# Experts grouped in threes by token count, with their order computed on the chip

## The chip, the cores and the metric

The kernel runs on one core of a Trainium2 chip. The metric is the device time of one launch in microseconds; lower is better. A core has five engines with queues of their own: TensorE (PE, matmuls; its weight loads are PEld), VectorE (DVE), ScalarE (ACT), GpSimd (POOL) and SyncE (SP, which here issues most DMAs). They meet through semaphores.

## The reference, cut to what matters

Two transformer layers over 256 tokens of 1024 features. Layer 0 mixes tokens by attention and a state-space scan, layer 1 by long convolutions (Hyena). Both end in a mixture of experts, and that alone is touched:

```python
scores = sigmoid(xf @ router_w)                       # 256 tokens, 64 experts
_, idx = top_k(scores + router_b, 6)
wts = sel / sum(sel) * 2.5
# for each expert e, over the tokens that chose it:
hid = silu(xb @ w_gate[e]) * (xb @ w_up[e])           # 1024 -> 256
ys  = (hid @ w_down[e]) * w                           # 256 -> 1024
routed = sum of ys at each token
shared = (silu(xf @ sh_gate) * (xf @ sh_up)) @ sh_down
return routed + shared
```

All is fp32. A token chooses 6 experts, so 1536 rows spread over 64 experts, 24 each on average. The counts of the reference's inputs, computed from it: at most 54 in layer 0 and 55 in layer 1; without the first four experts, the 21st largest count is 28 in layer 0 and 27 in layer 1.

## The kernel before, in words

Each layer's mixture has a setup and a loop.

The loop (`moe_pe`, L1013 to L1049, and its counterparts on the other engines) runs over 32 pairs of experts. The two experts of a pair have 64 slots each: rows 0 to 63 and 64 to 127 of a tile of 128 gathered tokens. An iteration n does, in TensorE's order: the first four of eight gate/up steps (`gate_up_half`, L925), the eight turns of the next pair's gathered rows (`turn_rows`), the last four steps, 18 of 24 bf16 matmuls that add the previous pair's result to its tokens (`to_tokens`, three bf16 parts by eight column blocks), two turns of the hidden rows, the other six matmuls to tokens, and the down projection (four steps). A gate/up or down step is one fp32 matmul per expert with 512 moving columns. The two write different halves of the partitions of one PSUM bank, so each uses one half of TensorE's columns:

```python
for g in range(2):
    rows = slice(g * S, (g + 1) * S)
    last = mm(ps[rows, GU, :], xgT[:, n % 2, k, rows], gate_up(slot_of(2 * n + g), k), ...)
```

Almost all matmuls go through one helper, `mm` (L617), so the profile has them under one line. An fp32 matmul appears as two instructions of each kind, called passes here. TensorE waits for the weights of both experts, for the turned rows, and for VectorE and ScalarE at each hand-over. The end of a down projection is signalled by `dn_mm`; VectorE's CAST of L1782 follows it at once, so its start marks the end of an iteration's down projection.

The weights of one expert are 3 MB (128 partitions of 24 KB) and lie in a ring of six slots. SP issues the loads in the order of the experts (`moe_loads`): experts 0 to 3 long before the loop, the shared expert into slot 1, expert 4 once all tables are written, expert 5 once the shared expert's down projection is done, and from 6 on two at a time after each `dn_mm`. So two pairs can be loaded or loading behind the one in work. Slot 0 first serves as scratch memory for the routing (`rtb`), which is why expert 4 waits.

The setup turns the router's scores into tables. VectorE finds the six best of each token (L1679 to L1700, ending with `route`), the weights (L1700 to L1704), and the weights' bf16 parts. TensorE counts with triangular matrices which place each token has in its expert (`pos_mm`). VectorE compares places with slot numbers (`one_hots`, eight sets of eight experts), TensorE multiplies that with token numbers and weights (`find_tokens`), and VectorE writes the results as gather indices, token numbers and weights (`tables`, in two parts, `idx_ready`). Between these, TensorE works on the shared expert. GpSimd gathers each pair's rows by an indirect DMA, three buffers deep. If an expert has more than 64 tokens, an overflow pass runs over all experts; no count here reaches it.

In the first half of the kernel (L728 to L800) stand some narrow matmuls that the prediction reads: `head_sum` (L745 to L747) writes 32 partitions at 32q, and `estimates` (L737 to L742) writes 64 partitions at 0 or 64. L760 to L764 run eight head sums and then `estimates(1)`; L790 to L794 run head sums and then `estimates(4)`.

## Time and profile before

| | |
|---|---|
| three runs | 1539.96, 1542.95, 1543.36 us (median 1542.95) |
| the profiled execution | span 1539.0 us from its first to its last instruction |
| TensorE busy | 1445.2 us, 94% |
| VectorE, ScalarE, GpSimd busy | 44%, 21%, 9% |
| moved by DMA | 515.22 MB, mean 335 GB/s |

Of the profiled execution its span is what is given; the fastest run is 1.0 us and the median 4.0 us above it. A busy TensorE is not one at its peak: the ends of matmuls are modelled, so that short waits between them can vanish; starts, and the starts of weight loads, are measured.

### The profile page before, as it was taken

How to read it: one execution, taken by the hardware profiler on the slowest of the kernel's cores; microseconds unless marked ns; L12 is line 12 of the kernel's file. 1: busy time of each engine (PE TensorE's matmuls, PEld its weight loads, DVE VectorE, ACT ScalarE, POOL GpSimd, SP SyncE). 2: the span in 40 equal slices, each digit the busy share in tenths (PEclk: the TensorE clock that was granted, in tenths of full speed). 3: DMA queues.
4: the chain of work that ended last, by engine and by line, in shares of the span. 5: the costliest groups of instructions: out<-in, count | busy, mean ns of one | idle time of the engine just before them, and what ended most of it. 6: DMA issues, size and time to landing. Idle time of an engine off the chain costs nothing.

```text
span 1539.0 us, 19857 instructions
## 1 busy us (share of the span) xinstructions
PE 1445.2 (94%) x8292; PEld 762.5 (50%) x8292; DVE 678.5 (44%) x1112; ACT 324.0 (21%) x535; POOL 143.7 (9%) x242
## 2 busy tenths in 40 slices
PE   4998788999999999999997999999999999999996
PEld 1444236764444444444445776874444444444443
DVE  5997642353333232333234688463233332323233
ACT  2235331401111111111112114021111111111111
POOL 0000780010000000000000000001000000000000
PEclk9998889899999999999997999999999999999998
DMA  9672954849999999999985770749999999999991
GB/s 379 234 164 69 226 212 196 327 192 416 429 425 429 427 427 427 426 426 424 425 357 172 300 284 41 317 147 389 428 425 427 428 427 425 428 426 424 425 396 46
DMA packets 52010, 515.22 MB, mean 335 GB/s; under 512 B 14604, under 2 KB 21516, under 8 KB 27916
## 3 DMA queue, kind: packets, MB, share of 16 engines
q1 hardware_dynamic: 42156, 499.18, 80.3%
q0 software_dynamic: 9216, 12.61, 2.3%
q10 hardware_dynamic: 544, 2.10, 0.3%
q8 instruction: 69, 1.13, 0.3%
q14 instruction: 25, 0.20, 0.0%
HBM read 530.13 MB, written 4.69 MB: 348 GB/s over the span
## 4 chain that ended last, share of the span: by engine, by line
PE 89%; DVE 4%; DMA 4%; issue 2%; ACT 1%; SPq 0%; DVEq 0%; ACTq 0%
PE ps L617 82%; PE ps L923 4%; DMA arena<-in_ada_w 3%; PE ps L364 2%; ACT arena L1189 1%; DMA arena<-in_w_shared 1%; SPq L408 0%; PE ps L662 0%; PE ps L870 0%; DVE arena L1620 0%; DVE arena L1621 0%; DVE arena L1644 0%; ACT L1189 0%; DVE arena L1638 0%; DVE arena L1618 0%
## 5 line engine op out<-in xcount | busy, mean ns | idle before, releaser
L617 PE MATMUL ps<-arena 128*64 128x512 f32 (+12 forms) x7316 | 1340.1, 444 | 72.3 <-ACT arena L1189 31.5
L617 PEld LDWEIGHTS ps<-arena 128*64 128x64 f32 (+7 forms) x7316 | 684.3, 140 | 717.8 <-issue 589.3
L1189 ACT ACTIVATE arena<-ps 128x512 f32<-128x512 f32 (+7 forms) x317 | 171.9, 542 | 917.7 <-PE ps L617 735.4
L1189 ACT ACTIVATE arena<-arena 128x1024 bf16<-128x1024 f32 (+8 forms) x158 | 114.8, 745 | 199.8 <-DVE arena L1784 88.8
L1782 DVE CAST arena<-ps 128x512 bf16<-128x512 f32 x64 | 44.3, 692 | 244.9 <-PE ps L617 244.9
L1774 DVE SCALAR_TENSOR_TENSOR arena<-arena,ps 128x256 f32<-128x256 f32 x64 | 30.8, 481 | 211.7 <-ACT arena L1189 211.7
L591 POOL TENSOR_TENSOR arena<-arena 128x1 f32<-128x1 f32 x62 | 12.3, 198 | 1087.7 <-PE ps L923 710.9
L1762 DVE TENSOR_TENSOR arena<-arena 128x1024 bf16<-128x1024 f32 x64 | 78.5, 1226 | 71.9 <-ACT arena L1189 71.9
L1784 DVE TENSOR_TENSOR arena<-ps,arena 128x1024 f32<-128x1024 f32 x64 | 78.4, 1224 | 2.2
L923 PE MATMUL ps<-arena 128*128 128x128 f32 x512 | 76.8, 273 | 0.0
L585 POOL DMA_INDIRECT arena<-h_scr,arena x64 | 64.9, 1014 | 48.7 <-POOL arena L591 47.0
L1778 DVE COPY arena<-ps 128x256 f32<-128x256 f32 x64 | 27.2, 425 | 94.6 <-PE ps L923 94.6
L923 PEld LDWEIGHTS ps<-arena 128*128 128x128 f32 x512 | 60.2, 141 | 0.0
L1758 DVE COPY arena<-ps 128x512 f32<-128x512 f32 x64 | 44.3, 692 | 27.8 <-PE ps L923 25.9
L364 PE MATMUL ps<-arena 128*24 128x512 f32 x256 | 36.5, 671 | 7.7 <-DMA arena<-in_ada_w 7.7
L1189 ACT ACT_TABLE_LOAD x15 | 19.2, 1283 | 67.9 <-PE ps L903 25.0
L1638 DVE TENSOR_REDUCE arena<-ps 128x1 f32<-128x512 f32 x16 | 11.1, 692 | 26.8 <-PE ps L617 26.6
L1768 DVE TENSOR_SCALAR arena<-arena 128x256 bf16<-128x256 f32 x64 | 22.3, 348 | 0.1
L1894 DVE SCALAR_TENSOR_TENSOR arena<-arena 128x512 f32<-128x512 f32 x28 | 21.1, 752 | 1.9 <-DMA arena<-in_ada_w 0.9
L1189 ACT ACTIVATE arena<-ps,arena 128x512 f32<-128x512 f32 (+3 forms) x29 | 17.0, 585 | 15.7 <-PE ps L617 14.8
L1721 DVE TENSOR_TENSOR arena<-arena 128x512 bf16<-128x512 f32 x32 | 19.8, 688 | 0.1
L364 PEld LDWEIGHTS ps<-arena 128*24 128x24 f32 x256 | 6.5, 107 | 26.9 <-issue 14.3
(198 smaller groups left out, 433.3 us busy)
## 6 DMA issues: line engine op xcount, KB each, us to landing
arena<-in_w_experts SPq DMA_DIRECT2D x128, 3072.0 KB, 22.8
arena<-in_ada_w SPq DMA_DIRECT2D x40, 1024.0 KB, 6.1
arena<-in_hy_w_in SPq DMA_DIRECT2D x6, 2048.0 KB, 9.9
arena<-in_ada_w SPq DMA_DIRECT2D x4, 2048.0 KB, 22.7
arena<-in_w_shared SPq DMA_DIRECT2D x2, 3072.0 KB, 11.3
arena<-in_hy_w_out SPq DMA_DIRECT2D x1, 4096.0 KB, 12.4
arena<-in_w_in SPq DMA_DIRECT2D x1, 2048.0 KB, 36.6
arena<-k_scr SPq DMA_DIRECT2D x16, 128.0 KB, 12.3
```

What stands on the lines that cost most here:

```text
L364: last = pe.matmul(ps[32 * k:32 * k + 2 * GROUP, 7, :], scz[:, 4 * half + k, a:a + 2 * GROUP], ada_half(i, half)[:, k], start=i == first a ...
L585: pool.indirect_dma_start(out, None, scr["h_scr"], bass.IndirectOffsetOnAxis(index, 0), bounds_check=L - 1, oob_is_err=False).then_inc(sem ...
L617: return pe.matmul(out, lhsT, rhs, start=start, stop=stop, skip_group_check=skip)
L923: return mm(out, in_, one, True, True) if first else pe.transpose(out, in_, one)
L1189: return act.activation(out, in_, func, **kw)
L1758: dve.tensor_copy(xgT[:, n % 2, 4:8].rearrange("p k t -> p (k t)"), ps[:, DN + 1, :]).then_inc(sem("xt_dve"), 1)
L1762: tt(yb[:, 2], yr, yb[:, 1], SU).then_inc(sem("y_dve"), 1)
L1768: ts(oh[:, n % 2], mcst("iota", 0, L), tokf[:, n:n + 1], None, ALU.is_equal).then_inc(sem("oh_ready"), 1)
L1774: stt(hh, sg, wtab[:, n:n + 1], ps[:, GU, FF:2 * FF], M, M).then_inc(sem("h_done"), 1)
L1778: dve.tensor_copy(hT2.rearrange("p f t -> p (f t)"), ps[:, HT, 0:2 * P]).then_inc(sem("hT_ready"), 1)
L1782: ch(dve.tensor_copy(yb[:, 0, 0:512], ps[:, DN, :]))
L1784: tt(yr, ps[:, DN:DN + 2, :].rearrange("p b n -> p (b n)"), yb[:, 0], SU).then_inc(sem("y_dve"), 1)
```

## The change

Experts 0 to 3 stay two pairs with 64 slots each. The other 60 are sorted on the chip by their token counts, largest first. The 20 largest get the 64-slot place of one of 20 groups, and each group takes two of the remaining 40 with 32 slots each: rows 0 to 63, 64 to 95 and 96 to 127 of the tile. So the loop has 22 iterations in place of 32, and a step of one of the 20 has three matmuls. SP reads each expert's number from memory and loads by it; three loads follow each `dn_mm` where two did. The expert in slot 0 is loaded in two parts, the first once the order is known. The ordering needs, per layer, eight small VectorE operations, two transposes, one matmul for the list of numbers and two that move the tables' columns into the new order; the overflow test needs six more operations and a matmul. The one-hot sets are six of four groups. The diff, cut to its core:

```diff
...
-S = 64
-NP = NE // 2
+S, HALF = 64, 32
+STATIC = 4
+PAIRS = STATIC // 2
+NG = PAIRS + (NE - STATIC) // 3
+BIG = STATIC + NG - PAIRS
 FIRST, GROUP = 4, 12
 SECOND, FILL_AT, LATER = 9, 11, 16
 CTAB_STEPS = 24
...
+
+
+def columns_of(n):
+
+    if n < PAIRS:
+        return [(2 * n, slice(0, S)), (2 * n + 1, slice(S, 2 * S))]
+    c = STATIC + 3 * (n - PAIRS)
+    return [(c, slice(0, S)), (c + 1, slice(S, S + HALF)), (c + 2, slice(S + HALF, 2 * S))]
+
...
+        unsorted = tiles(rtb + 24 * NE, 2, P)
+        unsorted_t = tiles(rtb + 28 * NE, 2, P)
+        sorting = at(rtb + 32 * NE, P)
+        loads, ahead = at(rtb + 34 * NE, NE), at(rtb + 35 * NE, NE)
+        rank_at = at(rtb + 37 * NE, NE)
+        own, rank, count, extent, crowded = (at(rtb + 38 * NE + i, 1) for i in range(5))
...
-            return 16 * (li * len(range(e % RING, NE, RING)) + e // RING + 1)
+            parts = li + 1 if e % RING == STATIC else 0
+            return 16 * (li * len(range(e % RING, NE, RING)) + e // RING + 1 + parts)
...
+
+                def expert_at(c):
+                    return sp.value_load(order[0:1, c:c + 1], min_val=0, max_val=NE - 1)
+                sp.wait_ge(sem("tables_ready"), 3 * li + 1)
+                e = expert_at(STATIC)
+                load(wring[:, slot_of(STATIC), RTB:], A["w_experts"][li, e][:, RTB:], f"w_slot{slot_of(STATIC)}")
+                sp.wait_ge(sem("tables_ready"), 3 * (li + 1))
+                load(wring[:, slot_of(STATIC), 0:RTB], A["w_experts"][li, e][:, 0:RTB], f"w_slot{slot_of(STATIC)}")
+                for c in range(STATIC + 1, NE):
+                    e = expert_at(c)
+                    if slot_of(c) == SHARED and c < RING:
+                        sp.wait_ge(sem("sh_down"), li + 1)
+                    else:
+                        sp.wait_ge(sem("dn_mm"), li * NG + group_of(c - RING) + 1)
+                    load(wring[:, slot_of(c)], A["w_experts"][li, e], f"w_slot{slot_of(c)}")
                 if li == 0:
+                    sp.wait_ge(sem("dn_mm"), NG - 1)
                     for n in range(3):
-                        sp.wait_ge(sem("dn_mm"), min(NP - 2 + n, NP - 1))
                         load(hyw[:, n], A["hy_w_in"][HYP[n]], f"hyw_in{n}")
...
-                for n in range(NP):
+                stand("tables_ready", 3 * li + 2)
+                for n in range(NG):
                     if n == GD - 1:
-                        stand("idx_ready", 2 * li + 2)
...
-                        for g in range(2):
-                            rows = slice(g * S, (g + 1) * S)
-                            last = mm(ps[rows, GU, :], xgT[:, n % 2, k, rows], gate_up(slot_of(2 * n + g), k), k == 0, k == KD - 1)
+                        for c, rows in columns_of(n):
+                            last = mm(ps[rows, GU, :], xgT[:, n % 2, k, rows], gate_up(slot_of(c), k), k == 0, k == KD - 1)
...
+                    for n in range(SG * q, min(SG * (q + 1), NG)):
...
-                            last = mm(ps[:, 2 if q == 0 else 1, 2 * NR * n:2 * NR * (n + 1)], selg[:, q % 2, t, a:a + 2].rearrange("p e s -> p (e s)"),
-                                      rparts[:, t, 2 * n:2 * n + 2].rearrange("p e c -> p (e c)"), t == 0, t == 1, skip=True)
+                            last = mm(table_of(n)[:, 0:NR * m], selg[:, q % 2, t, n % SG], rparts[:, t, c:c + m].rearrange("p e c -> p (e c)"), t == 0, t == 1, skip=True)
...
+                shared_gate_up(1, range(0, 4))
+                pe.wait_ge(sem("route"), 4 * li + 2)
+                for t in range(2):
+                    last = pe.transpose(ps[:, 3, t * P:(t + 1) * P], unsorted[:, t], ident)
+                last.then_inc(sem("hrow_mm"), 1)
+                shared_gate_up(1, range(4, KD)).then_inc(sem("sh_gu"), 1)
+                pe.wait_ge(sem("route"), 4 * li + 3)
+                mm(ps[0:1, 2, 2 * P:2 * P + NE], mcst("tok", 0, 1), sorting[:, 0:NE], True, True)
+                pe.wait_ge(sem("route_copied"), 6 * (li + 1))
+                for t in range(2):
+                    last = mm(ps[:, 2, t * P:(t + 1) * P], unsorted_t[:, t], sorting, True, True)
+                last.then_inc(sem("route_mm"), 1)
                 shared_gate_up(2)
+                shared_gate_up(3).then_inc(sem("sh_gu"), 1)
                 find_tokens(0)
...
                 find_tokens(1)
...
+                mm(ps[0:1, 0, 3 * NE:4 * NE], extent, ident[:, 0:NE], True, True).then_inc(sem("route_mm"), 1)
...
+                for k in range(NSETS - 2, KD):
+                    last = shared_down(k)
...
+                    for half in range(2):
                         for f in range(2):
-                            for g in range(2):
-                                rows = slice(g * S, (g + 1) * S)
-                                last = mm(ps[rows, DN + c, :], hT2[:, f, rows], w_down(slot_of(2 * n + g), f, c), f == 0, f == 1)
...
+                ch(dve.tensor_copy(rank_at[:, 0:STATIC], mcst("iota", 0, STATIC)))
+                placed = rank_at[:, STATIC:].rearrange("p (g m) -> p g m", m=3)
+                ch(dve.tensor_copy(placed[:, :, 0], mcst("iota", STATIC, BIG - STATIC)))
+                for m in range(2):
+                    ch(dve.tensor_copy(placed[:, :, 1 + m], mcst("iota", BIG, NE - BIG).rearrange("p (g m) -> p g m", m=2)[:, :, m]))
+                ch(ts(iota_last, mcst("iota_more", 2 * S, S), float(S), None, AD))
...
-                ch(tt(rt[:, :, :, 1], w_, over_experts(need), M))
...
+                ch(stt(unsorted[:, :, 0:NE], ps[:, 0, 0:2 * NE].rearrange("p (t e) -> p t e", t=2), 1.0, gt, AD, M))
+                ch.then(ts(unsorted[:, :, 0:NE], unsorted[:, :, 0:NE], -1.0, None, AD), "route")
+
+                counts = ps[:, 0, 2 * NE:3 * NE]
+                ch(stt(loads, counts, float(NE), mcst("iota"), M, SU))
+                ch(ts(loads[:, 0:STATIC], mcst("iota", 0, STATIC), -1.0, 1e6, M, AD))
+                ch(tt(ahead, loads, folded, M))
+                ch(dve.tensor_reduce(own, ahead, AX.X, AD))
+                ch(ts(ahead, loads, own, None, ALU.is_gt))
+                ch(dve.tensor_reduce(rank, ahead, AX.X, AD))
+                for h in range(2):
+                    rows = slice(h * NE, (h + 1) * NE)
+                    ins = ts(sorting[rows, h * NE:(h + 1) * NE], rank_at[rows], rank[rows], None, ALU.is_equal)
+                    ch(ins) if h == 0 else ch.then(ins, "route")
 
...
+                ch.then(ts(order, ps[0:1, 2, 2 * P:2 * P + NE], -1.0, None, AD), "tables_ready")
+                by_rank = ps[:, 2, 0:2 * P].rearrange("p (t n) -> p t n", t=2)
+                ch(dve.tensor_copy(pos, by_rank[:, :, 0:NE]))
+                ch(dve.tensor_copy(rt[:, :, :, 1], by_rank[:, :, NE:]))
...
-                ch(stt(pos, ps[:, 0, 0:2 * NE].rearrange("p (t e) -> p t e", t=2), 1.0, gt, AD, M))
-                ch(ts(pos, pos, -1.0, None, AD))
...
+                def one_hots(q):
+                    a, b = max(SG * q, PAIRS), min(SG * (q + 1), NG)
...
+                    c, n, g = columns_of(a)[0][0], b - a, a % SG
+                    of_groups = pos[:, :, c:c + 3 * n].rearrange("p t (g m) -> p t g m", m=3)
+                    ch(tt(selg[:, q % 2, :, g:g + n, 0:S], mcst("iota").unsqueeze(1).unsqueeze(1).broadcast_to([P, 2, n, S]),
+                          of_groups[:, :, :, 0].unsqueeze(3).broadcast_to([P, 2, n, S]), ALU.is_equal))
...
+                        ins = tt(selg[:, q % 2, t, g:g + n, S:].rearrange("p g (h s) -> p g h s", h=2), mcst("iota", 0, HALF).unsqueeze(1).unsqueeze(1).broadcast_to([P, n, 2, HALF]),
+                                 of_groups[:, t, :, 1:3].unsqueeze(3).broadcast_to([P, n, 2, HALF]), ALU.is_equal)
+                        ch(ins) if t == 0 else ch.then(ins, "sel_ready")
...
+                def tables(a, b, done):
...
+                    ch(dve.tensor_reduce(wtab[0:S, a:b], tab[0:S, :, 1:NR], AX.X, AD))
+                    ch(dve.tensor_reduce(wtab[S:S + HALF, a:b], tab[S:S + HALF, :, NR + 1:2 * NR], AX.X, AD))
+                    if a < PAIRS:
+                        ch(dve.tensor_reduce(wtab[S + HALF:, a:PAIRS], tab[S + HALF:, 0:PAIRS - a, NR + 1:2 * NR], AX.X, AD))
+                    t = max(a, PAIRS)
+                    ch.then(dve.tensor_reduce(wtab[S + HALF:, t:b], tab[S + HALF:, t - a:, 2 * NR + 1:3 * NR], AX.X, AD), done)
...
+                one_hots(0)
+                one_hots(1)
+                ch(tt(ahead, counts, folded, M))
+                ch(dve.tensor_reduce(count, ahead, AX.X, AD))
+                ch(ts(extent, rank, float(BIG), float(HALF), ALU.is_ge, M))
+                ch(ts(crowded, count, float(HALF), None, ALU.is_gt))
+                ch(tt(extent, extent, crowded, M))
+                ch.then(tt(extent, extent, count, AD), "route")
...
+                one_hots(2)
...
+                ch(dve.tensor_reduce(need[0:1, 0:1], ps[0:1, 0, 3 * NE:4 * NE], AX.X, ALU.max))
+                ch(dve.tensor_copy(flags[:, li:li + 1], need[0:1, 0:1]))
...
+                for t in range(2):
+                    ch(ts(shift[:, t], small[:, t], float(HALF), float(HALF), ALU.is_ge, M))
+                    ch(tt(small[:, t], small[:, t], shift[:, t], AD))
+                dve.wait_ge(sem("tab_mm"), NSETS * (li + 1))
+                tables(SG, NG, "tables_ready")
...
```

## Rows read from the trace of the kernel before

**Rows 1.** The page: busy time, slices, queues, chain, DMA issues (KB each, us to landing).

```profile
PE 1445.2 (94%) x8292; PEld 762.5 (50%) x8292; DVE 678.5 (44%) x1112; ACT 324.0 (21%) x535; POOL 143.7 (9%) x242
...
PE   4998788999999999999997999999999999999996
...
DMA  9672954849999999999985770749999999999991
...
q0 software_dynamic: 9216, 12.61, 2.3%
...
PE 89%; DVE 4%; DMA 4%; issue 2%; ACT 1%; SPq 0%; DVEq 0%; ACTq 0%
...
arena<-in_w_experts SPq DMA_DIRECT2D x128, 3072.0 KB, 22.8
```

**Rows 2.** Busy time by windows, one row each; the last columns are PEclk, DMA share, GB/s.

```profile
355.00:575.00 220.00, 220.00 (x1242) 100.82 (x1241) 74.57 (x104) 39.16 (x59) 17.80 (x30) 1.00 1.01 427
580.00:760.00 180.00, 174.93 (x969) 80.06 (x967) 59.13 (x82) 31.22 (x47) 13.17 (x23) 1.00 1.01 426
...
820.00:838.00 18.00, 13.22 (x52) 11.40 (x51) 8.61 (x22) 6.72 (x17) 0.00 (x0) 0.59 0.54 171
```

**Rows 3.** The bf16 copy after each down projection (L1782), first half, second half of the span.

```profile
L1782 DVE CAST arena<-ps x32: 691/691/692, 345.1 to 812.4; 128x512 bf16<-128x512 f32 x32
...
L1782 DVE CAST arena<-ps x32: 691/692/693, 1055.7 to 1522.0; 128x512 bf16<-128x512 f32 x32
```

**Rows 4.** The chain, from 512 and from 603 us: start us, us, what.

```profile
513.26 5.89 PE ps L617 x36
...
528.12 5.89 PE ps L617 x36
...
604.42 5.89 PE ps L617 x36
...
619.74 5.89 PE ps L617 x36
```

**Rows 5.** Timeline of weight loads, from 528 us: start, us, what, count, idle before.

```profile
528.05 0.20 PEld L617 LDWEIGHTS ps<-arena 128*64 128x64 f32 x4 [0.17 <-issue]
528.53 0.14 PEld L617 LDWEIGHTS ps<-arena 128*64 128x64 f32 x2 [0.29 <-issue]
...
531.64 2.18 PEld L617 LDWEIGHTS ps<-arena 128*128 128x128 bf16 x20 [0.81 <-issue]
```

**Rows 6.** L617 from 119.1 to 119.6 us (ns min/median/max), and weight loads after it.

```profile
L617 PE MATMUL ps<-arena x16: 377/380/404, 118.7 to 119.4; 96*32 96x256 f32 x16
...
119.75 1.38 PEld L617 LDWEIGHTS ps<-arena 128*64 128x64 f32 x34 [0.41 <-issue]
```

**Rows 7.** L617 at 144.3 us, the weight loads after it, and the window before.

```profile
L617 PE MATMUL ps<-arena x1: 1047/1047/1047, 144.3 to 144.3; 96*32 96x512 f32 x1
...
145.29 0.84 PEld L617 LDWEIGHTS ps<-arena 128*64 128x64 f32 x26 [1.65 <-issue]
...
141.80:145.20 3.40, 3.40 (x9) 0.36 (x4) 0.00 (x0) 1.26 (x2) 0.00 (x0) 0.50 0.02 5
```

**Rows 8.** Loads of expert weights from 329 to 770 us, then the last two's landing.

```profile
L408 SPq DMA_DIRECT2D arena<-in_w_experts x60: 327/328/1404, 329.5 to 769.5; - x60
...
DMA to landing us min/median/max: 10.7/22.8/31.9
...
DMA to landing us min/median/max: 21.4/24.9/28.3
```

**Rows 9.** Timeline of VectorE, 307.4 to 330.3 us.

```profile
311.49 2.50 DVE L1721 TENSOR_TENSOR arena<-arena 128x512 bf16<-128x512 f32 x4
316.39 0.22 DVE L1728 TENSOR_SCALAR arena<-ps,arena 128x4 f32<-128x4 f32 x1 [2.40 <-PE ps L617]
...
320.75 6.11 DVE L1721 TENSOR_TENSOR arena<-arena 128x512 bf16<-128x512 f32 x10
```

**Rows 10.** Windows again, from 145.2 us.

```profile
145.20:148.60 3.40, 3.40 (x68) 2.52 (x68) 2.35 (x1) 2.64 (x5) 0.00 (x0) 1.00 0.00 0
```

More of the change, by code:

```diff
@@ L290, in overflow @@
         def overflow(li, eng, body):
-            r = eng.value_load(flags[:, li:li + 1], min_val=0, max_val=L)
-            for s in range(1, L // S):
+            r = eng.value_load(flags[:, li:li + 1], min_val=0, max_val=L + HALF)
+            for s in range(1, L // S + 1):
                 with eng.If(r > s * S):
@@ L940, in to_tokens @@
                         for s in range(3):
-                            last = mm(acc(k), yb[:, s, k * P:(k + 1) * P], oh[:, n % 2], False, n == NP - 1 and s == 2, skip=True)
+                            last = mm(acc(k), yb[:, s, k * P:(k + 1) * P], oh[:, n % 2], False, n == NG - 1 and s == 2, skip=True)
                     return last
@@ L1760, in rest_of_rows @@
                 def rest_of_rows(n):
-                    dve.wait_ge(sem("y_act"), 2 * (li * NP + n) + 2)
+                    dve.wait_ge(sem("y_act"), 2 * (li * NG + n) + 2)
                     tt(yb[:, 2], yr, yb[:, 1], SU).then_inc(sem("y_dve"), 1)
-                for n in range(NP):
+                for n in range(NG):
                     if n >= 1:
```

202 lines of the change are left out of this document (98 added, 104 removed).

## The prediction

> **What bounds the kernel now.** I read the page first, then the stage where the time is. The page gives TensorE 94% of the span and 89% of the chain that ended last, with DMA at only 4% [rows 1]. The slices show two long stretches, slices 10 to 20 and 28 to 38, in which both TensorE and DMA read 9 [rows 1]. These are the expert loops of the two layers. The reader is to see in the windows that TensorE and DMA are both full there: TensorE busy 220.00 of 220.00 us at the full granted clock, with DMA share 1.01 at 427 GB/s, in the first half of the loop; 174.93 of 180.00 us and 1.01 in the second [rows 2]. The eviction that follows each pair's down projection runs from 345.1 to 812.4 and from 1055.7 to 1522.0: 32 pairs per layer, 467.3 and 466.3 us between the first and the last [rows 3]. The chain of waits shows the same step of two successive pairs start at 513.26 and 528.12, 14.87 us apart; later at 604.42 and 619.74, 15.32 us apart, which is TensorE waiting for weights [rows 4].
>
> So there are two bounds within 3% of each other. The weights of a pair are 6.29 MB and its gathered rows 0.20 MB (12.61 MB over 64 pairs; both [rows 1]), 15.2 us at 427 GB/s; TensorE needs 14.87. The change takes a third of the TensorE iterations away and no byte. What matters is therefore what one iteration will cost.
>
> **What a pair costs TensorE.** One iteration has eight gate/up steps and four down steps, and each step is one matmul per expert, in fp32, in two passes. The weight loads come in twos every 0.43 us [rows 5]: one 64-column pass of both experts at once, since the two write different halves of the array. A block of four steps, 8 such passes, lasts 3.59 us (528.05 to 531.64): 0.48 for the first, six of 0.43, and 0.52 for the last before the engine turns to a full-width matmul [rows 5]. Three blocks are 10.8 us of 14.87; the remaining 4.1 us (row turns, hidden turns, the 24 bf16 matmuls to tokens) depend on the number of groups only.
>
> **What a group of three costs.** A step now has a 64-column matmul and two 32-column ones. Whether these overlap decides the result, and this order does not occur in the loop before. The nearest rows are at 118 to 120 us and at 145 us, where 32-column and 64-column matmuls follow each other. Sixteen 32-column passes start from 118.7 to 119.4, four column tiles at a time (so four tiles of one width do overlap); they are 256 wide, so a pass takes half of 0.43 us, and the last four are through some 0.2 us after 119.4. The 64-column weights load only at 119.75, after 0.41 us in which no weights load [rows 6]. In the code no wait stands between the two (L761, then L764 and L741). Second case: at 144.3 the last 32-column pass begins (L747 with q = 3, partitions 96 to 127), at the 1.2 GHz level (granted 0.50 from 141.80 to 145.20), where 512 columns take twice 0.43 us. The next instruction (L794, L741) writes partitions 0 to 63, which that pass does not use; its weights still load only at 145.29, 0.86 + 0.13 us later [rows 7]. A wait for an eviction stands ahead of that one, met long before. Both times the engine finished the narrow tile, spent another 0.1 us and only then began another tile width, although the columns were disjoint. Tiles of one width don't do that: the sixteen narrow passes of rows 6, 0.22 us each, took 0.9 us in all and not 3.5.
>
> By these rows a step is: 64-column pass one to pass two 0.48 (first pass of a block, above), pass two to the switch 0.52, the two 32-column tiles together 0.45 to 0.48, their second pass to the switch back 0.52, in all 1.98 us. Four steps are 7.9 us against 3.59, so a block costs 4.3 us more and a group of three 12.9 us more: 14.87 + 12.9 = 27.8 us. The two fixed groups keep 14.87. The bounds: below, an iteration can't be shorter than its loads in a burst. Three loads issued when the queue is empty take 10.7 us for the first [rows 8] and half of 15.32 us [rows 4] for each more, 26.1 us. Above, 30 us, if the narrow weight loads are exposed too. I take 27.8, since it is built from durations of this kernel.
>
> The Trainium skill (TensorEngine Tiling, Key Properties) says that a change of tiling mode, though not a change of tile, drains TensorE; it gives no price. The same skill (TensorE: Matmul & The Clock Gate, Measured speedup vs the span model) has three column tiles overlap almost fully, which would leave the group at 14.87 us; that is the second case below.
>
> **The sum.** From the first to the last down projection: 14.87 + 20 x 27.8 = 570.9 us against 467.3 and 466.3, so +103.6 and +104.6.
>
> Before the loop, per layer. VectorE's chain to the one-hot sets starts them at 311.49 [rows 9]. New ahead of them are eight small operations for ranks and sorting (about 0.2 us each, as the one at 316.39 [rows 9]), 1.6 us; a round trip through TensorE behind four shared matmuls, about 2 us; and three reads of the sorted tables, 0.9 us. That makes 4.5 us. The casts and the position operations only move. Six one-hot sets of 1.65 us take the place of eight of 1.2 (ten operations in 6.11 us), 9.4 against 9.8. Twelve more small operations (counts, extents, shifts) are 2.4 us, and the tables lose four, 0.7. Part of this falls into VectorE's idle 2.40 us before 316.39 [rows 9]. Tables were complete at 329.5, where the load of expert 4 starts [rows 8]; I take 4 us later, ends 0 and 8. TensorE's added work there (two transposes, four narrow matmuls, two reorderings) is about 1.5 us, inside the wait that it now has for VectorE. The five copies ahead of the scores lie in VectorE's idle time before the exponentials are ready and cost nothing; with less cover they would cost 1 us.
>
> On SP's queue every expert load has a register read before it. It stands ahead of the wait, so the first of three is ready when the group ends, and the others follow while the first still moves for 7 us: nothing. The slot of the fifth expert loads in two parts; the loop does not need it before its third group. On POOL the gathers start some 4 us later, of which the first two must land before the first group; that is in the 4 us. The three projection loads of 2 MB now all wait for the last group but one; they have 27 us for 6.3 MB, 15 us at 427 GB/s, so nothing. The end of the span is unchanged.
>
> Sum: 1539.0 + 103.6 + 104.6 + 2 x 4 = 1755 us of span. The runs' median, 1542.95, is 4 us above this execution's span (lowest 1539.96), so I predict 1759 us. TensorE is then the bound by 1.7 us per group over DMA.
>
> **The rivals.**
> - Tiles side by side, DMA sets the pace (10%). For it: each tile width alone overlaps [rows 5, 6]. Against it: rows 6 and 7. A group would need 14.87 us of TensorE and 23.2 us of DMA. From the end of the first group (345.1) to the landing of the last expert (769.5 + 28.3 = 797.8 [rows 8]) 58 experts took 452.7 us. That moves with the start by 4 us, and the last group comes after it as now (812.4 less 797.8, 14.6 us). TensorE would idle 8 us per group; in a stretch with lulls of that kind (13.22 us busy of 18.00) the clock was granted 0.59 [rows 2], which adds about 2 us to the last group. Together +6 per layer: 1543 + 12 = 1555 us.
> - Faster (4%). The place is the DMA queue, and the condition again that tiles overlap. 58 experts with their rows are 188.2 MB, 441 us at 427 GB/s, where 452.7 were taken. If three loads queued together keep all DMA engines at that mean, it gives 12 us per layer against the 4 lost and 2 for the clock: 1543 - 12 = 1531 us. It decides from the point where a group costs TensorE under 23 us.
> - Half the array lowers the clock (2%). Then passes take 0.85 us and a group over 50: above 2600 us. Against it: with 32-column tiles alone busy from 141.8 to 145.2 [rows 7], the next stretch was granted 1.00 [rows 10].
> - The change doesn't do what it says (1%): an expert behind the 24 largest has more than 32 tokens, and the overflow pass runs over 64 experts at 10.7 us at least each, +685 us. The reference's inputs give 28 and 27 tokens to the largest of these in the two layers, so I hold it for excluded but for an error.
>
> **How the numbers follow.** The forecast has 83%. Its own ends are 26.1 and 30 us per group and 0 and 8 us per setup, by the same sum: 1683 and 1855. I place the range at 1675 to 1825, which leaves out the other cases (17%) and little of this one. A measurement of this kernel can tell 0.2%, 3 us, from no change. Faster: the second rival, 4%. Same: 3%, of the first rival. Slower: 83 + 7 + 3 = 93%.
>
> **What would show it.** Right: the eviction of the down projection comes 22 times per layer, twice about 14.9 and then 27.8 us apart; weight loads of 32 columns come in twos, with 0.5 us between different widths; DMA falls to about 350 GB/s in the loop; the clock stays 1.00. Wrong: starts 23 us apart with TensorE waiting for in_w_experts (first or second rival), or passes of three widths in 0.43 us. If the loop is right and the setup is not, the first down projection moves by something other than 4 us.

## The result, and the profile after

The changed kernel takes 1772.49 us (median of 4 runs, 1769.14 to 1774.63) against 1543.15 us for the kernel before on the same chip (4 runs): ratio 1.150, 95% interval 1.147 to 1.153. The forecast was 1759 us, 13.5 us less. The profiled execution has a span of 1772.7 us, 233.7 more than the one of before, where the sum gave 216.

The page of the changed kernel, the lines that answer to [rows 1]:

```profile
PE 1675.3 (95%) x7552; PEld 656.3 (37%) x7552; DVE 584.0 (33%) x1022; ACT 272.2 (15%) x457; POOL 119.6 (7%) x202
...
PE   4997789899999999999998999989999999999997
...
DMA  9556828578787887878766834677787887878770
...
PE 89%; DMA 4%; DVE 3%; ACT 1%; issue 1%; SPq 0%; DVEq 0%; ACTq 0%
```

TensorE is as full as before (95%), while DMA has fallen from 9 to 7 and 8 in the slices of the loops. A window inside the first loop, columns as in [rows 2]:

```profile
400.00:900.00 500.00, 500.00 (x1929) 136.09 (x1930) 88.14 (x124) 46.25 (x71) 17.92 (x31) 1.00 0.83 347
```

TensorE busy 500.00 of 500.00 us at the full granted clock; DMA at a share of 0.83 and 347 GB/s (427 before). The copy that follows each down projection, in the first and the second layer:

```profile
L1879 DVE CAST arena<-ps x22: 691/692/692, 354.6 to 929.9; 128x512 bf16<-128x512 f32 x22
...
L1879 DVE CAST arena<-ps x22: 691/692/692, 1180.6 to 1755.8; 128x512 bf16<-128x512 f32 x22
```

22 of them in 575.3 us per layer, against 32 in 467.3 and 466.3 [rows 3]. The starts of the single copies lie 14.87 us apart once, 27.94 once, then 28.09 eighteen times, and 26.9 at the last. The weight loads of one block (the four down steps) and the beginning of the next show why, columns as in [rows 5]:

```profile
526.73 2.18 PEld L657 LDWEIGHTS ps<-arena 128*128 128x128 bf16 x20 [0.84 <-issue]
...
529.79 0.19 PEld L657 LDWEIGHTS ps<-arena 128*64 128x64 f32 x2 [0.21 <-DVE arena L1875]
530.80 0.14 PEld L657 LDWEIGHTS ps<-arena 128*32 128x32 f32 x4 [0.81 <-issue]
531.78 0.19 PEld L657 LDWEIGHTS ps<-arena 128*64 128x64 f32 x2 [0.84 <-issue]
532.78 0.14 PEld L657 LDWEIGHTS ps<-arena 128*32 128x32 f32 x4 [0.81 <-issue]
...
545.69 0.30 PEld L657 LDWEIGHTS ps<-arena 128*128 128x128 f32 x2 [0.84 <-issue]
```

One step is 1.99 us: the two passes of the 64-slot expert begin at 529.79, the four narrow weight loads only 1.00 us later, the next step's wide ones 0.98 us after that. Each bracket of 0.8 us is a time in which no weights load. The reading, which the first two experiments test, is that the array finishes one width before it begins the other. From 529.79 to 545.69 are eight steps, 15.90 us, where eight took 7.0 before (534.7 to 541.7).

Where the 233.7 us are, by stages of the two profiled executions: the loops +108.0 and +109.0; the two setups +5.6 and +6.0 (below); 3.9 before the first row turn, where the changed code has only five small copies on VectorE that nothing waits for, and 1.4 between the layers. Most of the 3.9 goes with the granted clock of that execution: the same instruction of TensorE is 0.9 us early at 30 us and 2.8 us late at 46 us. The rest comes in small shifts to and fro after that. The stretch in before and in after:

```profile
34.00:46.00 12.00, 9.33 (x35) 4.19 (x36) 9.91 (x28) 4.64 (x9) 0.00 (x0) 0.86 1.05 395
```

```profile
34.00:46.00 12.00, 9.70 (x29) 4.17 (x30) 6.41 (x21) 4.64 (x9) 0.00 (x0) 0.50 1.05 397
```

In this execution the clock was at its lower level from 34 to 46 us (0.50 against 0.86). Over the executions of the twelve kernels below the first row turn starts between 295.8 and 304.6 us, and the stretch between the layers takes 199.9 to 204.6 us (199.2 in before, 200.6 in after), so several microseconds between any two single executions are of this kind.

### The profile page after: what moved, and what is told of

Its sections match the earlier page's. It is cut to its first block, busy times and chain, and to the rows that moved or that the text cites. A ratio compares the mean times of both kernels' runs of the same rounds, so it can differ in the third digit from the quotient of the medians.

```text
span 1772.7 us, 18620 instructions
## 1 busy us (share of the span) xinstructions
PE 1675.3 (95%) x7552; PEld 656.3 (37%) x7552; DVE 584.0 (33%) x1022; ACT 272.2 (15%) x457; POOL 119.6 (7%) x202
## 4 chain that ended last, share of the span: by engine, by line
PE 89%; DMA 4%; DVE 3%; ACT 1%; issue 1%; SPq 0%; DVEq 0%; ACTq 0%
PE ps L657 85%; DMA arena<-in_ada_w 4%; PE ps L963 2%; PE ps L395 2%; ACT arena L1240 1%; DMA arena<-in_w_shared 1%; PE ps L702 0%; SPq L439 0%; DVE arena L1806 0%; PE ps L910 0%; ACT L1240 0%; DVE arena L1803 0%; DVE arena L1691 0%; DVE arena L1916 0%; DVE arena L1697 0%
## 5 line engine op out<-in xcount | busy, mean ns | idle before, releaser
L657 PE MATMUL ps<-arena 128*32 128x512 f32 (+13 forms) x6732 | 1586.0, 466 | 71.2 <-ACT arena L1240 30.1
L657 PEld LDWEIGHTS ps<-arena 128*32 128x32 f32 (+7 forms) x6732 | 593.3, 136 | 1053.1 <-issue 934.4
L1240 ACT ACTIVATE arena<-ps 128x512 f32<-128x512 f32 (+8 forms) x259 | 141.2, 545 | 1230.2 <-PE ps L657 904.8
L1879 DVE CAST arena<-ps 128x512 bf16<-128x512 f32 x44 | 30.4, 692 | 342.7 <-PE ps L657 342.7
L1240 ACT ACTIVATE arena<-arena 128x256 f32<-128x256 f32 (+8 forms) x138 | 93.6, 700 | 172.4 <-DVE arena L1881 61.0
L1859 DVE TENSOR_TENSOR arena<-arena 128x1024 bf16<-128x1024 f32 x44 | 53.9, 1225 | 49.4 <-ACT arena L1240 49.4
L1881 DVE TENSOR_TENSOR arena<-ps,arena 128x1024 f32<-128x1024 f32 x44 | 53.9, 1224 | 1.5
L963 PE MATMUL ps<-arena 128*128 128x128 f32 x352 | 52.8, 273 | 0.0
L625 POOL DMA_INDIRECT arena<-h_scr,arena x44 | 44.7, 1016 | 33.0 <-POOL arena L631 32.4
L963 PEld LDWEIGHTS ps<-arena 128*128 128x128 f32 x352 | 41.4, 141 | 0.0
L1691 DVE TENSOR_REDUCE arena<-ps 128x1 f32<-128x512 f32 x16 | 11.1, 692 | 29.1 <-PE ps L657 28.9
L1865 DVE TENSOR_SCALAR arena<-arena 128x256 bf16<-128x256 f32 x44 | 15.3, 347 | 0.0
```

The lines of the kernel that those rows point to most:

```text
L625: pool.indirect_dma_start(out, None, scr["h_scr"], bass.IndirectOffsetOnAxis(index, 0), bounds_check=L - 1, oob_is_err=False).then_inc(sem ...
L657: return pe.matmul(out, lhsT, rhs, start=start, stop=stop, skip_group_check=skip)
L963: return mm(out, in_, one, True, True) if first else pe.transpose(out, in_, one)
L1240: return act.activation(out, in_, func, **kw)
L1859: tt(yb[:, 2], yr, yb[:, 1], SU).then_inc(sem("y_dve"), 1)
L1879: ch(dve.tensor_copy(yb[:, 0, 0:512], ps[:, DN, :]))
```

## The experiments

Times are medians, ratios go against the kernel before on the same chip. "Group" is the distance between two down projections in the loop.

**Four tiles of one width.** The 64-slot expert's matmul is written as two of 32 columns.

```diff
+def tiles_in(n):
+    c, rows = columns_of(n)[0]
+    halves = [(c, slice(0, HALF)), (c, slice(HALF, S))] if n >= PAIRS else [(c, rows)]
+    return halves + columns_of(n)[1:]
...
-                        for c, rows in columns_of(n):
+                        for c, rows in tiles_in(n):
                             last = mm(ps[rows, GU, :], ...)
```

(and the same in the down projection)

> In the 20 groups of three the 64-slot expert's matmul is written as two of 32 columns (rows 0 to 31 and 32 to 63), so that all four tiles of a step have one width. Theory A (the change of tile width drains TensorE, tiles of one width run side by side): a block of four steps takes 3.6 us again, TensorE needs 15 us per group, and DMA sets the pace at 23 us per group (58 experts in 441 to 453 us); 1560 us, between 1535 and 1575. Theory B (not the width but the number of matmuls per step costs, each narrow matmul taking its own time): four matmuls in place of three cost at least what three do, 28 us per group or more; 1770 us or above. Theory C (only two tiles run side by side): 2 x 0.86 us per step, 7 us per block, 25 us per group; 1650 us.

Measured: 1560.48 us, ratio 1.013 (1.010 to 1.016), 212 us less than the changed kernel, though each step now has four matmuls in place of three. Weight loads in the middle of the loop:

```profile
507.06 0.16 PEld L664 LDWEIGHTS ps<-arena 128*32 128x32 f32 x8 [0.17 <-issue]
507.52 0.13 PEld L664 LDWEIGHTS ps<-arena 128*32 128x32 f32 x4 [0.30 <-issue]
...
509.67 0.13 PEld L664 LDWEIGHTS ps<-arena 128*32 128x32 f32 x4 [0.30 <-issue]
510.64 2.18 PEld L664 LDWEIGHTS ps<-arena 128*128 128x128 bf16 x20 [0.84 <-issue]
```

Four loads of 32 columns within 0.13 us, every 0.43 us, and a block from 507.06 to 510.64: 3.58 us, the 3.59 of the pairs [rows 5]. Four tiles of 32 columns cost what two of 64 do. TensorE's timeline shows the new bound:

```profile
500.67 5.70 PE L664 MATMUL ps<-arena 128*32 128x512 f32 x34 [6.88 <-issue]
...
507.06 5.95 PE L664 MATMUL ps<-arena 128*32 128x512 f32 x52
...
512.96 4.39 PE L664 MATMUL ps<-arena 128*128 128x256 bf16 x38
523.90 2.79 PE L664 MATMUL ps<-arena 128*32 128x512 f32 x12 [6.55 <-issue]
```

The group's work is over by 517.4 and the next begins at 523.90: about 7 us in which TensorE waits for the weights of the third expert, which land at 523.7. Theory A holds; B and C fall.

**The order by width.** The tiles keep their widths; each block issues all wide matmuls first, then the narrow ones.

```diff
+def by_width(n):
+
+    cols = columns_of(n)
+    return [cols] if n < PAIRS else [cols[:1], cols[1:]]
...
-                    for k in range(k0, k0 + 4):
-                        for c, rows in columns_of(n):
-                            last = mm(ps[rows, GU, :], ...)
+                    for tiles in by_width(n):
+                        for k in range(k0, k0 + 4):
+                            for c, rows in tiles:
+                                last = mm(ps[rows, GU, :], ...)
```

(and the same in the down projection)

> The tiles keep their widths, but each block of four steps first issues the four matmuls of the 64-slot expert and then those of the two others, so the width changes twice per block instead of eight times. Theory A: the overlap of the 64-column tile with the narrow ones stays lost (16 passes of 0.43 us, 6.9 us per block), and only the drains go, six of 0.13 us per block: 7.15 us against 7.95, 25.7 us per group, 1677 us, between 1665 and 1690. Theory B (the cost is one of the number of matmuls): no change, 1772 us. A third, that a narrow tile overlaps a wide one if it isn't interleaved with it: 3.6 us per block and the DMA pace, 1560 us.

Measured: 1695.10 us, ratio 1.100 (1.096 to 1.104), above theory A's 1665 to 1690 and far from the others. Weight loads of one block:

```profile
503.02 0.19 PEld L663 LDWEIGHTS ps<-arena 128*64 128x64 f32 x2 [0.17 <-issue]
503.51 0.14 PEld L663 LDWEIGHTS ps<-arena 128*64 128x64 f32 x1 [0.29 <-issue]
...
505.66 0.14 PEld L663 LDWEIGHTS ps<-arena 128*64 128x64 f32 x1 [0.29 <-issue]
506.61 0.14 PEld L663 LDWEIGHTS ps<-arena 128*32 128x32 f32 x4 [0.81 <-issue]
507.07 0.12 PEld L663 LDWEIGHTS ps<-arena 128*32 128x32 f32 x2 [0.31 <-issue]
...
509.22 0.12 PEld L663 LDWEIGHTS ps<-arena 128*32 128x32 f32 x2 [0.31 <-issue]
510.18 2.18 PEld L663 LDWEIGHTS ps<-arena 128*128 128x128 bf16 x20 [0.84 <-issue]
```

The wide expert now takes eight passes alone (503.02 to 506.61, 3.59 us) and the narrow pair eight more (506.61 to 510.18, 3.57 us): 7.16 us, as theory A had it, and a group that waits for nothing takes 25.69. So the drains are the smaller part of the 13.2 us that a group of three costs over a pair: eight more passes of 0.43 us per block, three blocks, are 10.3 us of lost overlap, and the remaining 2.9 us are drains, of which this order saves 3 x 0.8. The time is 18 us over the estimate, and 13 of them are in the groups, which take 26.0 us on average ((535.0 - 14.9) / 20 in the first layer). In that layer 15 of the 18 in the middle are longer than 25.69. They wait for their third load: three issued at 520.6, 521.7 and 522.8 landed at 531.9, 539.7 and 547.1, and the next group's first weights went into the array at 547.25.

**TensorE's own pace.** From the seventh place on a load moves 256 of 6144 columns.

```diff
-                    load(wring[:, slot_of(c)], A["w_experts"][li, e], f"w_slot{slot_of(c)}")
+                    part = slice(0, FF) if c >= RING else slice(None)
+                    load(wring[:, slot_of(c), part], A["w_experts"][li, e][:, part], f"w_slot{slot_of(c)}")
```

With four tiles:

> As the run with four 32-column tiles, but from the seventh place on an expert's load moves 1/24 of its bytes (256 of 6144 columns), so that TensorE's own pace is seen (it multiplies with what stood in the slot). Theory A: 14.9 us from one down projection to the next in all 22 groups, about 314 us per layer for the loop, 1235 us in all. If four tiles are issued slower than two, 16 to 19 us per group, 1270 to 1400 us.

On the changed kernel:

> The changed kernel with the same small loads (1/24 of the bytes from the seventh place on). If TensorE alone sets the pace of the changed kernel, nothing changes: 28.09 us per group, 1772 us. If contention with the weight loads has a part in it, the groups get shorter, by 1 to 5 us each, 1570 to 1730 us.

Measured: 1247.81 us and 1767.71 us (one run each; from the seventh place on most weights are left out, so the results are not the reference's). The copies of the first layer with four tiles, and then on the changed kernel:

```profile
L1887 DVE CAST arena<-ps x22: 690/692/693, 353.0 to 663.5; 128x512 bf16<-128x512 f32 x22
```

```profile
L1880 DVE CAST arena<-ps x22: 690/692/692, 347.7 to 923.0; 128x512 bf16<-128x512 f32 x22
```

With four tiles 22 groups take 310.5 us: 14.87, 15.00, then 14.84 each and 13.52 at the last. The whole is 13 us over the 1235 expected, though the loop is below its 314; that stays open. A group of three in equal tiles costs TensorE what a pair costs. On the changed kernel nothing moves: 575.3 us, 28.09 per group, with DMA at 24 GB/s. Contention with the loads has no part in its loss.

**The DMA pace.** With four tiles the loop took 467.8 and 469.0 us, as long as the pairs did, though TensorE idles. The copies of the first layer in that run, then two windows, a long one and the start of one group:

```profile
L1886 DVE CAST arena<-ps x22: 690/691/693, 347.7 to 815.4; 128x512 bf16<-128x512 f32 x22
...
400.00:740.00 340.00, 247.02 (x1909) 99.24 (x1905) 73.97 (x103) 39.10 (x59) 16.73 (x29) 0.86 1.00 417
500.60:504.00 3.40, 3.33 (x16) 0.92 (x20) 0.00 (x0) 0.00 (x0) 0.00 (x0) 0.50 1.03 441
```

DMA is at a share of 1.00 throughout and moves 417 GB/s, where the pairs moved 426. The second row shows the other cost of the idle time: after it the clock is granted 0.50 for 3.4 us, and the first weight loads come every 0.85 us. Is the rate that of the numbers read from memory, or of the scattered addresses? With four tiles, SP's `expert_at(c)` now returns c, so the loads go through fixed addresses in order:

> Four tiles as in the first run, but SP loads the experts by their place number, without a read from memory, so the results belong to the wrong experts. The loop with four tiles moves 9.72 MB per group in 23.6 us, 412 GB/s, where the pairs of the kernel before moved 424. Theory R (the order of addresses, or the addresses from registers, lower the rate): 22.9 us per group, 12 to 14 us less per layer, 1535 us. Theory Q (three loads behind each other share the engines unevenly, whatever their addresses): no change, 23.6 us per group, 1560 us.

Measured: 1558.20 us (one run), groups 23.56 and loops of 468.4 and 469.5 us. Neither the addresses nor the registers matter; theory Q's number holds. Its mechanism, an uneven sharing of the engines, was not tested.

**The setup, first try.** The hidden product of the shared expert moves up in VectorE's queue, here on top of the four tiles as in all that follows.

```diff
                 one_hots(1)
+                dve.wait_ge(sem("sh_gu"), 2 * li + 2)
+                dve.wait_ge(sem("sh_sg"), li + 1)
+                tt(hTs.rearrange("p f t -> p (f t)"), sgs, ps[:, 7, :], M).then_inc(sem("sh_hidden"), 1)
                 ch(tt(ahead, counts, folded, M))
```

> Four 32-column tiles per step as in the first run, and VectorE forms the shared expert's hidden product right behind the second set of one-hots instead of behind the overflow operations, the first tables and the third set. In the profile of the changed kernel TensorE stands idle for 4.19 us before 329.49, until that product is there, and then has 15.65 us of work before the second half of its first gate/up. Theory: this wait, not the completion of the tables, set the start of the loop, so the loop starts 4 to 4.5 us earlier per layer; 1551 us against 1560.5, between 1548 and 1554. Rival: the tables set it, then the wait reappears in front of the first gate/up and nothing is gained, 1560 us.

Measured: 1560.97 us, ratio 1.012 (1.009 to 1.016), no gain. TensorE's timeline:

```profile
320.49 0.27 PE L664 MATMUL ps<-arena 128*1 128x64 f32 x2 [1.70 <-DVE arena L1842]
323.70 6.95 PE L664 MATMUL ps<-arena 128*128 128x12 bf16 x46 [2.94 <-DVE arena L1813]
```

The product comes 3.8 us earlier, counted from the first row turn, but 0.27 us of work later TensorE stands for 2.94 us at the next thing in its queue, the third set of one-hots (L1813), which the move has pushed back. The wait wasn't at the tables, as the rival had it, nor gone: it changed its place.

**The setup, second try.** TensorE does two of the eight shared down projections ahead of that set.

```diff
+                shared_down(0)
+                shared_down(1)
                 for q in range(2, NSETS):
                     find_tokens(q)
-                    shared_down(q - 2)
+                    shared_down(q)
```

> As the run with the hidden product moved up, and TensorE now does the first two of the shared expert's eight down projections before the tables of the third set of one-hots, where it stood idle for 2.94 us behind the one-hots (L1813). Theory: VectorE's chain of one-hots and TensorE's order together set the start; from the first row turn to the first down projection 46 us (between 45.5 and 47) in place of 51, 1551 us in all. Rival: the tables themselves are the bound, VectorE completes them 33.1 us after the first row turn, and then at least 47.5 us pass and the gain is under 3.5 us per layer, 1554 us or more.

Measured: 1553.16 us, ratio 1.009 (1.006 to 1.011); 47.9 and 49.0 us from the first row turn to the first down projection, against 51.0 and 51.3.

```profile
317.80 2.20 PE L664 MATMUL ps<-arena 128*1 128x64 f32 x10 [1.69 <-DVE arena L1844]
321.02 1.33 PE L664 MATMUL ps<-arena 128*128 128x12 bf16 x12 [1.01 <-DVE arena L1815]
322.69 1.33 PE L664 MATMUL ps<-arena 128*128 128x12 bf16 x12 [0.34 <-DVE arena L1815]
324.33 2.60 PE L664 MATMUL ps<-arena 128*128 128x12 bf16 x22 [0.31 <-DVE arena L1815]
```

Work now fills the wait, and three smaller ones (1.01, 0.34, 0.31) are left, each for a set of one-hots. By the number the rival was nearer (47.5 us or more), not by its mechanism: behind the last of these waits, from 324.33 on, TensorE has 9.8 us of its own work up to the second half of the first gate/up (334.14), while the tables were complete at 328.4. So far as this profile shows, the one-hots and TensorE's own order set the start together.

**Loads in two parts.** The gate/up part of a slot is loaded again once the gate/up matmuls of its group are done, the down part after the down projection.

```diff
+                for g in range(group_of(NE - 1 - RING) + 1):
+                    for done, part in (("gu_mm", slice(0, WGU)), ("dn_mm", slice(WGU, WEXP))):
+                        for c in range(RING, NE):
+                            if group_of(c - RING) == g:
+                                e = expert_at(c)
+                                sp.wait_ge(sem(done), li * NG + g + 1)
+                                load(wring[:, slot_of(c), part], A["w_experts"][li, e][:, part], ...)
...
+                    if n >= PAIRS:
+                        pe.wait_ge(sem(DOWN_IN[n % 2]), down_landed(li, n))
```

On the first try of the setup, and on the second:

> The previous kernel, with each expert's load from the seventh place on in two parts: the gate and up weights (2 MB) once the group in the slots has done its gate/up matmuls, the down weights (1 MB) once its down projection is done. Theory: with four tiles of one width the loop is bound by DMA, so only its ends can give: the loads of the loop can start up to 4 us earlier per layer, and the last group works on its gate/up while its down weights still land, which takes 14.6 us behind the last landing to about 8. 2 x (4 + 7) us less than the previous one: 1529 us, between 1522 and 1540. Rival: more and smaller transfers and their issues lower the DMA rate by 1 to 2 per cent, 5 to 9 us per layer, and take that back: 1540 to 1551 us.

> The same with every load from the seventh place on split into a gate/up and a down part. The two changes lie in different places, so they should add: 1547 us for the split less 2 x 4.5 to 5 us for the setup, 1537 to 1538 us, which would be 0.2 to 0.3 per cent below the kernel before. Rival: an earlier start only lets the DMA queue, which is full anyway, lag more in one of its engines, and the result stays at 1545 us or above.

Measured: 1547.13 us (ratio 1.003, 1.001 to 1.005) and 1543.07 us (ratio 1.002, 1.000 to 1.004). The first lies above the theory's 1522 to 1540 and in the rival's 1540 to 1551. The second lies between its theory (1537 to 1538) and its rival (1545 or above): 4 us under the first, where 9 to 10 were expected, so the two changes do not simply add. The loops are 460.8 and 461.8 us in the first, 8 to 9 less than the 469.6 and 469.9 without the split, where 11 were expected. The transfers from 400 to 740 us of the second:

```profile
DMA packets 14746, 143.10 MB, mean 421 GB/s; under 512 B 2579, under 2 KB 2579, under 8 KB 3428
...
arena<-in_w_experts SPq DMA_DIRECT2D x45, 2048.0 KB, 30.3
arena<-in_w_experts SPq DMA_DIRECT2D x42, 1024.0 KB, 29.6
```

A part takes 29 to 30 us from issue to landing. The last of an expert's 16 DMA engines finished up to 19.6 us after the first, against 6.5 at most with four tiles and whole loads. So the expectation is split. Its end of the loop came: the last down projection is over 9.2 us behind the last landing in the first run, against 15.3 and 15.7 without the split. Its earlier start was mostly lost: the first loads are issued 5.6 us before the first down projection ends, but the last landing comes only 1.7 to 2.7 us sooner after it (451.6 and 452.6 against 454.3 us).

**Only the ends in two parts.** The loads of places 6 to 9 and 61 to 63 are split, the others whole.

> As the previous one, but only the first four and the last three experts' loads of the loop are split, the others whole. In the run with all loads split the groups took 23.7 us in the middle against 23.56 with whole ones, and one of the 16 DMA engines landed up to 16 us after the first, against 5. Theory: the lag comes from the many transfers queued behind each other, and without it 2 to 5 us per layer are gained: 1530 to 1534 us. Rival: the lag is that of one slow engine whatever the sizes; the same as with all loads split, 1537 us.

Measured: 1538.45 us (12 runs, 1535.96 to 1542.87), ratio 0.9986 (0.9970 to 1.0001). The same stretch:

```profile
DMA packets 8338, 141.54 MB, mean 416 GB/s; under 512 B 1864, under 2 KB 1864, under 8 KB 2713
...
arena<-in_w_experts SPq DMA_DIRECT2D x42, 3072.0 KB, 19.8
```

The whole loads land in 20 us again and no engine lags more than 6.4 us in the first layer and 7.4 in the second. The median is 4.6 us less than with all loads split, as the theory had it, though the ranges of the twelve runs overlap, and it is not as low as its 1530 to 1534. It is 234 us faster than the changed kernel. Against the kernel before it is 2 us faster, which lies inside what the measurement can tell from no change.

**The same on the pairs.** All loads of the kernel before in two parts, and then the two ends alone:

> The kernel before the change, pairs of 64 and 64 slots in a fixed order, with the same split of the loads into a gate/up part and a down part. Theory: in its loop DMA sets the pace in the second half, 0.45 us per pair, and the last pair waits for its landing. With slots given back earlier the loop runs at TensorE's pace from end to end: 30 x 14.87 + 13.53 = 459.6 us in place of 467, 1526 us in all, between 1524 and 1533. Rival: the DMA engines are full either way and the earlier issue only lengthens the queue: 1541 us.

> The kernel before the change, pairs of 64 and 64 slots in a fixed order, with the loads split into a gate/up and a down part only at the two ends of the loop: for the first two pairs of loads that follow a pair (experts 6 to 9) and for the last pair. With every load split nothing was gained (1539.34 us against 1541.38), the pace in the second half was 15.5 us per pair against 15.31, and the loads lagged. Theory: the loss of pace comes from the many split loads, as in the threes, where splitting the ends alone was 4.6 us faster than splitting all; then the ends' gain remains here too: the loop falls from 467 to between 460 and 463 us per layer and the kernel takes 1529 us, between 1525 and 1535. Rival: with pairs TensorE's own pace (14.87 us) and DMA's (15.31) are so near each other that the last pair doesn't wait for its landing, so that only the earlier start counts, 2 to 3 us per layer, 1536 us or above.

Measured: 1539.34 us (ratio 0.9996, 0.997 to 1.002) and 1539.75 us (ratio 0.9988, 0.997 to 1.0006). With all loads split the second half ran at 15.5 us per pair. With the ends alone the loop is what it was:

```profile
L1802 DVE CAST arena<-ps x32: 690/692/693, 340.7 to 807.8; 128x512 bf16<-128x512 f32 x32
```

467.1 us, and 466.5 in the second layer. Even the rival's 2 to 3 us from the earlier start did not come. In the kernel before, the last three distances of the first layer are at TensorE's pace (14.87, 14.87, 13.53; in the second layer one of them is 15.99): its wait lies in pairs 17 to 28, so neither end is where time can be had.

## Why the prediction was right

- **The bound.** Right, and shown: the loss is TensorE's. With 1/24 of the bytes the loop is as long.
- **The cost of a step.** Forecast 1.98 us from two places ahead of the loop [rows 6, 7], measured 1.99. Both halves of the reading are shown by runs: equal widths side by side cost one pass (first run), and unequal ones don't overlap whatever their order (second run). The Trainium skill (TensorEngine Tiling, Key Properties) says that a change of tiling mode drains TensorE; the trace agrees, and prices it: two passes of 0.43 us and the drain behind them take 0.98 to 1.00 us, so 0.12 to 0.14 us per change. Most of the loss is not the drain but the overlap that is gone, 10.3 of the 13.2 us of a group (second run).
- **The group.** 27.8 forecast, 28.09 measured. Two terms are each a little short: three blocks are 23.85 us (12 steps of 1.987) where 12 of 1.98 are 23.76, and the rest of an iteration is 4.24 against 14.87 - 3 x 3.59 = 4.10. Over the groups, of which the last is 26.9, that is 4.4 us per layer.
- **The setup.** 4 us forecast (0 to 8), 5.6 and 6.0 measured, from the first row turn to the first copy: 300.6 to 345.1 and 1011.6 to 1055.7 before, 304.5 to 354.6 and 1130.5 to 1180.6 after. First row turns before, then after:

```profile
L954 PEld LDWEIGHTS ps<-arena x16: 139/141/287, 300.6 to 303.4; 128*128 128x128 f32 x16
...
L954 PEld LDWEIGHTS ps<-arena x16: 139/141/230, 1011.6 to 1013.9; 128*128 128x128 f32 x16
```

```profile
L993 PEld LDWEIGHTS ps<-arena x16: 139/141/337, 304.5 to 307.3; 128*128 128x128 f32 x16
...
L993 PEld LDWEIGHTS ps<-arena x16: 139/141/337, 1130.5 to 1133.3; 128*128 128x128 f32 x16
```

The size is near, the path was not the one named. The forecast made the tables the limit. In the changed profile they are complete at 336.7, 32.2 us after the first row turn where it was 28.9 before, and TensorE is still in the shared down projections. The hidden product of the shared expert and TensorE's work behind it, in the kernel before:

```profile
320.15 0.69 DVE L1749 TENSOR_TENSOR arena<-arena,ps 128x512 f32<-128x512 f32 x1
...
320.89 7.57 PE L617 MATMUL ps<-arena 128*128 128x8 bf16 x74 [0.79 <-DVE arena L1749]
...
335.67 3.66 PE L617 MATMUL ps<-arena 128*64 128x512 f32 x16
```

And in the changed one:

```profile
328.75 0.69 DVE L1838 TENSOR_TENSOR arena<-arena,ps 128x512 f32<-128x512 f32 x1
...
336.51 0.22 DVE L1823 TENSOR_REDUCE arena<-ps 32x18 f32<-32x54 f32 x1
```

```profile
329.49 6.71 PE L657 MATMUL ps<-arena 128*1 128x64 f32 x48 [4.19 <-DVE arena L1838]
...
345.14 3.66 PE L657 MATMUL ps<-arena 128*64 128x512 f32 x16
```

TensorE waited 4.19 us for the hidden product (L1838), which stands in VectorE's queue behind the sets of one-hots, the overflow operations and the first tables, and then had 15.65 us of work of its own. The step of the prediction that failed is "tables were complete at 329.5; I take 4 us later": the item that TensorE waits for was another one in the same queue, 4.7 us late relative to the first row turn (24.2 against 19.5 us), and the longer TensorE order added 0.9. That delay is not one item's: with the product moved up, TensorE waited for the next one-hots and the setup took 51.0 us (run above). So the 4 us were near the 5.6 and 6.0 in part by luck.
- **The lower bound of a group.** "An iteration can't be shorter than its loads in a burst", 26.1 us (10.7 + 15.32 is 26.0), does not hold in general. The four equal tiles ran at 23.56 us: the next three loads were issued at 517.6 to 519.8, before the third of the group ahead had landed at 523.7, so DMA never stood empty. It does hold where TensorE's work takes longer than the DMA pace: sorted by width, three loads needed 26.5 us from the first issue to the third landing, and the groups averaged 26.0. So the margin "by 1.7 us per group over DMA" is 4.5 us against the DMA pace. The 23.2 us of DMA in the first rival is not worked out; 452.7 us for 58 loads give 23.4.
- **What lies around it.** 3.9 + 1.4 us of the profiled execution lie outside the stretches from the first row turn to the last down projection, and executions of kernels with the same code there differ by more (above). They were in no term. With 8.8 us from the loops and 3.6 from the setups they make, to 0.2, the 17.5 us between the spans forecast and measured; the median lies 2.1 us below that execution's own time, 1774.63.
- **The rivals.** Tiles side by side (10%) does not happen with mixed widths, but its working is that of the first run: it gave 1555 us, and four equal tiles measured 1560.48. Its two terms were there: DMA at a share of 1.00, and the lower clock after each idle 7 us. The faster one (1531 us) asked that three queued loads run at 427 GB/s; they ran at 417. The clock did not fall in the loop of the changed kernel (1.00), and 13 us over the forecast leave no room for the 685 of an overflow pass.
- **What was named to look for.** 22 copies per layer came, but with one distance of 14.87 where the text says two (its own sum has one), and then 28.09. The narrow loads came in fours, not in twos, since both passes of the two tiles load together, and the idle time between widths is 0.8 us, not 0.5. DMA moved 347 GB/s (about 350 named), and the clock was 1.00.

## What to carry to other kernels

Before two matmuls on disjoint columns are counted as parallel, look in the trace for the same two widths one behind the other: here equal widths ran side by side (four of 32 as cheaply as two of 64), unequal ones one after the other, and cutting the wide one to the narrow width gave back 212 of 229 us. Fewer iterations over the same bytes gain nothing where DMA is within 3% of being the bound already; here the third of the iterations that went was worth nothing even at full overlap. When an item is moved up in one engine's queue, look at what that pushes back: its reader may wait there as long.

## What was not expected of the hardware

- With every load issued earlier and in two parts, landing took 29 to 30 us against 20, one of the 16 engines lagged by up to 19.6 us, and the groups in the middle took 23.71 us against 23.56, though the window from 400 to 740 us shows no lower rate (421 against 416 GB/s). The lag grew load by load through the loop. Whether the number of loads, their size or their earlier issue does it, and why one engine lags, was not tried. Whole loads alone do not prevent it: in the kernel before the lag grows too, to 12 to 15 us in the second half of its first loop.
- Three whole loads per group moved 417 GB/s at a DMA share of 1.00, two per pair 426 at 1.01. Neither addresses nor registers explain it (fixed numbers: the same); what does stays open.
- With four tiles, after 6 to 7.4 us in which no weights loaded, TensorE began the groups looked at (from 500.6, 523.9 and 798.8 us) at a granted clock of 0.50, for 3.4, 4.0 and 5.6 us of work. The last of these is the last group of the layer, where no wait for DMA hides it.
